# The four stage blocks of a hybrid decoder end in a barrier that GpSimd joins by semaphores alone

### Which function is being tuned?

```python
def _even_layer(x, mk, mv, C0, n0, m0, norm_g, w_in, ...):
    xn = _rms(x, norm_g)
    q, k, v, o, ig, fg, g_a, u, vb, g_b, xq, g_x = _split(xn @ w_in, EVEN_SPLITS)
    ...
    hA, C, n, m = _mlstm(...)                       # matrix memory, 4 heads
    yA = hA * jax.nn.sigmoid(o) * jax.nn.silu(g_a)
    yB = _gmlp(u, vbn, w_s, b_s) * jax.nn.silu(g_b)
    yX = _mem_attn(heads(xq, XA_HEADS), mk, mv, mem_qn).reshape(B, T, XA_W) * jax.nn.silu(g_x)
    y = jnp.concatenate([yA, yB, yX.astype(yA.dtype)], axis=-1) @ w_out
    return x + y.astype(x.dtype), (C, n, m), vbn

def _odd_layer(x, pos, mk, mv, attend, norm_g, w_in, qn, kn, w_out, mem_qn):
    xn = _rms(x, norm_g)
    q, k, v, g_c, qi, wi, ki, xq, g_x = _split(xn @ w_in, ODD_SPLITS)
    ...
    yC = attend(q, k, v, qi, wi, ki).reshape(B, T, AT_W) * jax.nn.silu(g_c)   # top-256 keys of an indexer
    yX = _mem_attn(heads(xq, XA_HEADS), mk, mv, mem_qn).reshape(B, T, XA_W) * jax.nn.silu(g_x)
    y = jnp.concatenate([yC, yX.astype(yC.dtype)], axis=-1) @ w_out
    return x + y.astype(x.dtype), (k, v, ki)
```

### Which lines change?

Blocks are made with `no_gpsimd_drain=True`: GpSimd's DRAIN at the block's end (L54) is left out, and GpSimd joins that barrier by its semaphore instructions alone. The other engines keep theirs. The barriers that clear semaphores (L88, L77) are as before, with a DRAIN on GpSimd too.

```diff
     def block(self, last=False):
         self.ctx.callback(self.clear_range if last else self.clear)
-        return self.ctx.enter_context(self.nc.Block())
+        return self.ctx.enter_context(self.nc.Block(no_gpsimd_drain=True))
```

### What does the profiler show before the change?

How to read it: one execution, slowest core, us unless ns; L and a number is a source line. 1 busy time by engine, 2 the same in 40 slices (tenths; PEclk the granted TensorE clock), 3 DMA queues, 4 the chain that set the end, 5 groups by cost and what they waited for, 6 DMA issues and landing times. The chain is left out here.

```text
span 1791.0 us, 25876 instructions
## 1 busy us (share of the span) xinstructions
PE 1709.5 (95%) x9077; PEld 1316.5 (74%) x9077; DVE 935.9 (52%) x2214; ACT 604.0 (34%) x1280; POOL 425.9 (24%) x665
## 2 busy tenths in 40 slices
PE   6999999999999999999999999999999599999999
PEld 5666788777788887887776566788767367777887
DVE  6412653323586665221541467888879575574111
ACT  3110332111122113110311346878856355574000
POOL 4301222100143352000362001121004665420000
PEclk9999999999999999999999999999999799999999
DMA  6433443455556468221323112333533585443231
GB/s 220 134 100 114 129 117 108 157 164 159 172 180 192 137 205 307 106 96 42 119 83 107 57 59 73 96 119 121 177 133 115 177 254 161 131 156 112 83 124 48
DMA packets 145196, 239.18 MB, mean 134 GB/s; under 512 B 21222, under 2 KB 75398, under 8 KB 145066
## 3 DMA queue, kind: packets, MB, share of 16 engines
q1 hardware_dynamic: 120650, 172.75, 29.9%
q0 software_dynamic: 18352, 57.29, 10.1%
q10 hardware_dynamic: 6064, 7.47, 1.2%
HBM read 171.21 MB, written 66.17 MB: 133 GB/s over the span
## 5 line engine op out<-in xcount | busy, mean ns | idle before, releaser
L1285 PE MATMUL ring_acc<-ring_w_hi,layer_xT_hi 128*128 128x512 f32 x640 | 261.0, 408 | 0.2 <-PE all_banks L1428 0.2
L1287 PE MATMUL ring_acc<-ring_w_hi,layer_xT_lo 128*128 128x512 f32 x640 | 249.9, 390 | 0.0
L1286 PE MATMUL ring_acc<-ring_w_lo,layer_xT_hi 128*128 128x512 f32 x640 | 249.6, 390 | 0.0
L2855 PE MATMUL front_acc<-front_w_hi,front_xT_hi 128*128 128x512 f32 x520 | 217.2, 418 | 9.5 <-DVE front_w_lo L3404 5.6
L2856 PE MATMUL front_acc<-front_w_lo,front_xT_hi 128*128 128x512 f32 x520 | 203.9, 392 | 0.0
L2857 PE MATMUL front_acc<-front_w_hi,front_xT_lo 128*128 128x512 f32 x520 | 203.8, 392 | 0.0
L1285 PEld LDWEIGHTS ring_acc<-ring_w_hi,layer_xT_hi 128*128 128x128 f32 x640 | 120.3, 188 | 31.9 <-issue 9.0
L1287 PEld LDWEIGHTS ring_acc<-ring_w_hi,layer_xT_lo 128*128 128x128 f32 x640 | 120.1, 188 | 26.2
L1286 PEld LDWEIGHTS ring_acc<-ring_w_lo,layer_xT_hi 128*128 128x128 f32 x640 | 120.4, 188 | 25.3 <-issue 2.6
L3169 ACT ACTIVATE front_index_rows<-odd_bias,front_candidate,front_minus_sign 128x1024 bf16<-128x1024 f32 (+1 forms) x124 | 133.0, 1078 | 10.5 <-DVE front_candidate L3490 10.4
L2855 PEld LDWEIGHTS front_acc<-front_w_hi,front_xT_hi 128*128 128x128 f32 x520 | 97.6, 188 | 49.9 <-issue 18.8
(11 more groups left out here) (712 smaller groups left out, 3487.8 us busy)
## 6 DMA issues: line engine op xcount, KB each, us to landing
all_w<-in_w_even POOLq DMA_DIRECT2D x80, 256.0 KB, 3.7
h_even<-layer_st SPq DMA_DIRECT2D x79, 256.0 KB, 2.2
all_w<-in_w_odd POOLq DMA_DIRECT2D x61, 256.0 KB, 3.7
h_odd<-front_st SPq DMA_DIRECT2D x55, 256.0 KB, 2.1
layer_scratch<-h_even SPq DMA_DIRECT2D x46, 256.0 KB, 3.1
all_scratch<-in_w_mem SPq DMA_DIRECT2D x32, 256.0 KB, 3.9
all_scratch<-h_even SPq DMA_DIRECT2D x32, 256.0 KB, 3.4
all_scratch<-x SPq DMA_DIRECT2D x14, 512.0 KB, 3.8
```

Of the source, the lines that this page charges most:

```text
L1285: T.matmul(out[0:rows, :], xh[:, kk, to], wh[:, r, :], start=(kk == 0), stop=False)
L1286: T.matmul(out[0:rows, :], xh[:, kk, to], wl[:, r, :], start=False, stop=False)
L1287: ins = T.matmul(out[0:rows, :], xl[:, kk, to], wh[:, r, :], start=False, stop=(kk == KC - 1))
L2855: T.matmul(out[0:rows, :], xh[:, k, to], wh[:, r, :], start=(k == 0), stop=False, skip_group_check=True)
```

### What were the times without the change?

| what | us |
| --- | --- |
| runs | 1792.38 (1790.32 to 1795.52) |
| profiled execution, own time | 1792.64 |
| its span | 1791.0 |
| TensorE matmul busy | 1709.5 (95%) |
| VectorE / ScalarE / GpSimd busy | 935.9 / 604.0 / 425.9 |

### Did it help?

New time over old: 1.0101, so slower.

The changed kernel takes 1811.87 us (median; 1808.06 to 1816.83), the kernel before beside it 1792.5 us: a ratio of 1.0101, 95% interval 1.0086 to 1.0116, so 15.4 to 20.8 us slower.

What follows compares the result with a forecast made beforehand. TensorE was taken to bound the stages, with the change acting only at their four ends, where every engine stands still. Terms of +7.0, +1.3, +1.7 and +5.7 us gave +15.7, from 1792.4 to 1808 us, range 1801 to 1812.

Steps and rivals of the forecast that it cites:

- What bounds at the ends: At the four stage ends: GpSimd's DRAIN runs under other engines' work at three; only at the third does the barrier wait.
- The tempting saving of 5.8 us: Third stage end: SyncE arrives at 1403.3, the DRAIN ends at 1409.1; removing it looks worth 5.8 us.
- The main cause: Stage ends: the DRAIN's work moves to the first clearing barrier, reached only when all engines have met, where nothing covers it.
- What sets its length: GpSimd's DRAINs: 7.0, 1.3, 7.3 and 5.7 us for 84, 15, 89 and 69 DMAs issued, 0.08 us each.
- The sum: Four stage ends: +7.0, +1.3, +1.7 and +5.7 us, together +15.7 us, from 1792.4 to 1808 us.
- The slower start behind a stop: Behind the stage ends: a longer stop may leave TensorE's clock low for a little longer, perhaps 1 us.
- The other side: Clearing barriers' DRAIN stays at 34 ns; third end saves 5.8 us, others nothing: 1786.6 us; faster by over 0.3%: chance 0.07.

### Why was the prediction right?

**What bounds at the ends.** It said that GpSimd's DRAIN ran under other engines' work at three of the four stage ends and held the barrier at the third alone. That was so: from the last engine's arrival to the next stage's work it took 7.3 us before at the third end, and 1.2 to 1.4 at the others. The tempting saving of 5.8 us there (by the rows it is 5.7) did not come; that end grew by 1.5 us, because the DRAIN now begins 0.2 us behind the last engine instead of 1.6 us ahead of it.

**The main cause.** It said that the DRAIN isn't removed but moves into the barrier right behind, which clears the stage's semaphores and drains GpSimd too, and that it can start there only when all engines have met. This is the cause of the loss. In the changed kernel GpSimd's DRAINs in the clearing barriers take 6.93, 1.27, 7.32 and 5.70 us, where they had taken 0.03 to 0.04; in the first of them nothing else runs for 8.1 us. With the change kept and a DRAIN added at the end of GpSimd's own program in each stage, the kernel took 1793.35 us, the kernel before beside it 1794.08 (ratio 0.9996, interval 0.9985 to 1.0008).

**What sets its length.** It said 0.08 us for each DMA that GpSimd issued since the last DRAIN, and not a wait for transfers. The four lengths are 6.93, 1.27, 7.32 and 5.70 us for 84, 15, 89 and 69 DMAs: 0.082 to 0.084 us each. A fixed 0.04 us and 0.082 us for each DMA gives all four within 0.02 us. It does not go by bytes or packets: GpSimd's DMA queue moved more of both in the first stage of the kernel before than in the third (6976 packets and 23.07 MB against 5584 and 16.00), and yet the DRAIN for the 89 DMAs of the third takes longer than the one for the 84 of the first. Its rows for the two stages:

```profile
q0 software_dynamic: 6976, 23.07, 10.6%
```

```profile
q0 software_dynamic: 5584, 16.00, 9.5%
```

With one more DRAIN behind the third stage's last load, that one took 7.4 us beyond the load's issue, and the one at the end, after 30 more tensor operations, 0.04 us. What GpSimd does for each DMA in that time stays open. The Trainium skill, page "DMA: Bandwidth & Descriptors", section "SWDGE vs HWDGE vs iDMA", says that a GpSimd core computes the descriptors of such DMAs and that their rings lie in SBUF; some clean-up of these would fit, which is argued only and which no run here shows.

**The sum.** +7.0, +1.3, +1.7 and +5.7 us were forecast for the four ends; +6.9, +1.2, +1.5 and +5.7 were traced, so the mechanism and its sizes held in the traced execution, which took 1808.06 us. The median is 1811.87, only 0.1 us inside the range of 1801 to 1812, and the forecast's +15.7 us lies at the edge of the measured 15.4 to 20.8. That the median fell inside the range is partly luck: some 2 to 4 us are in none of the terms. The profiled execution has a mean granted clock of 0.985, the five others 0.980 to 0.983, and they are 2.5 to 8.8 us longer; executions of the kernel before also spread from 1790 to 1799 us. Whether the longer stops bring the lower clock isn't settled, but such a loss came without them too. With the change in the last block alone, where no work follows the stop, the kernel was 6.1 to 12.7 us slower for a DRAIN of 5.7, and its trace lost 8.0 us in the third stage (granted clock 0.98 instead of 1.00), ahead of anything that was changed. With the change in the first three blocks alone it was 7.9 to 14.7 us slower for ends of 9.6.

**The slower start behind a stop.** It allowed perhaps 1 us, outside its sum, for a lower clock of TensorE behind a longer stop. Behind the first end TensorE ran at a granted clock of 0.50 for five microseconds, against 0.66 before, but in the kernel before it waited 0.51 us for VectorE at the end of that stretch. Five microseconds on it was as far behind as at the start, 5.9 us, and the stage as a whole took 160.9 us against 161.2. So no such cost shows behind that stop in the trace.

**The other side.** The rival was that the DRAIN in the clearing barriers does no such work and stays at 34 ns, which would have given 1786.6 us; it took 1.27 to 7.32 us instead. A saving of that size does come once the DRAIN's work is really out of the way at the third end: with GpSimd's DRAINs put back by hand, and the third one some 70 us ahead of its stage's end, the kernel took 1790.3 us, the kernel before beside it 1797.34 (ratio 0.9967, interval 0.9954 to 0.998), 3.6 to 8.3 us less.

### What carries over to other kernels?

Before a wait or a DRAIN is taken out of a barrier, look at what stands behind it: if the next barrier has one too, the work moves there and starts later, and what was covered becomes exposed. A DRAIN of GpSimd took about 0.08 us here for each DMA issued since the last one, so put it by hand where GpSimd waits anyway, behind its last DMA and well ahead of the meeting of all engines, above all at a stage end where the barrier now waits for GpSimd. The gain here was at most 8 us of 1792, and small enough to vanish in the spread of a single set of runs. An instruction that counts as neither busy nor idle doesn't show in the busy shares; query its line.

### What did the hardware show beyond the forecast?

GpSimd's DRAIN repeats to some nanoseconds (7324 ns in the changed kernel and again with the change in three blocks; 5701 ns twice), while a stage can vary by far more between executions of the same instructions: the third took 551.5 us in one trace and 559.5 in another. The second, of 161 us, stayed between 160.9 and 161.2 in all eight traces. One such loss shows as a granted clock of 0.94 instead of 1.00 over 30 us in the middle of the first stage, with 148 matmuls instead of 165.

A slower stage can hide a wait behind it. Where the third stage took 559.5 us, GpSimd's DRAIN began 4.5 us ahead of the last engine's arrival instead of 1.6 us, so more of it was covered and the stage's end cost 4.4 us instead of 7.3.

The kernel with one early DRAIN saved 5.7 us at the third end in both of its traces. Its time was 1.4 us under the kernel before in one set of runs (95% interval of the ratio 0.9979 to 1.0003) and about 4.7 in another (0.9963 to 0.9985). It had hardly moved itself (1792.67 and 1791.47 us); the kernel before had, from 1794.08 to 1797.34.
